# Last layer: the final sum and norm inside the expert stage

## The edit

In the last layer the stage for the final sum and norm is gone; its work stands at the end of the expert stage. The gate values are computed earlier and are brought into block order by a second set of one-hot products (`gate_hot`, `gate_ps`). VectorE takes each down product out of PSUM times gate and `GA` (ScalarE copied it before), so that the stored rows need only be added. The trunk rows are loaded into the weight buffers `w1[2]` and `w3[2]` as these come free, the gathered rows go to the other weight buffers, all sixteen gathers without a wait between them. In both layers the wait for the last stores stands behind the overflow loop, and the loop takes six blocks a step (five steps for 30 blocks, ten before).

```diff
-TRIO = 3
+TRIO = 6
...
+    LAST = layer == DEPTH - 1
+    H0 = 1 if LAST else 0
...
+            xf = [quarter((w1, w3)[t // 4][2], t) for t in range(n)]
+            ya = [quarter(w1[t // 4], t) for t in range(n)]
+            yb = [quarter(w3[t // 4], t) for t in range(n)]
...
             def _(sp):
+                if LAST:
+                    for w, free, r0 in ((w1, w1_free, CTX), (w3, w3_free, CTX + 4 * P)):
+                        sp.wait_ge(free, NE + 1)
+                        sp.dma_start(w[2]..., rows(net.x, r0, 4 * P)...).then_inc(xf_in, 16)
...
             def _(pool):
+                    if LAST and k == 1:
+                        pool.wait_ge(gate_ps, 1)
...
                 overflow(pool, extra)
+                if LAST:
+                    pool.wait_ge(all_stored, 1)
+                    for t in range(n):
+                        for j, y in enumerate((ya, yb)):
+                            pool.indirect_dma_start(y[t], None, net.ye, ...net.row[:, t0 + t, j:j + 1]...
+                                                    ).then_inc(y_in[t], 16)
...
             def _(act):
+                    act.dma_start(GA[:], net.mod[layer][0][5 * D:6 * D].partition_broadcast(P)).then_inc(c_in, 16)
+                    act.dma_start(gain[:], ins["g_final"].partition_broadcast(P)).then_inc(c_in, 16)
...
-                    act.activation(yo[b][:], ps[:, DN:DN + 2, :], ACT.Copy).then_inc(y_done, 1)
+                    if not LAST:
+                        act.activation(yo[b][:], ps[:, DN:DN + 2, :], ACT.Copy).then_inc(y_done, 1)
                     act.wait_ge(y_done, k + 1)
                     act.dma_start(rows(net.ye, row0), yo[b][:]).then_inc(done, 16)
...
-                for b in range(2):
-                    act.wait_ge(stored[b], 16 * ((K + 1 - b) // 2))
...
                 overflow(act, extra)
+                for b in range(2):
+                    act.wait_ge(stored[b], 16 * ((K + 1 - b) // 2))
+                if LAST:
+                    act.sem_inc(all_stored, 1)
+                    for t in range(n):
+                        s = stat[t % 2]
+                        act.wait_ge(summed, t + 1)
+                        act.activation(flat, ya[t], ACT.Square, accum_out=s[:, 0:1]).then_inc(sq_done, 1)
+                        act.wait_ge(var_done, t + 1)
+                        act.activation(s[:, 2:3], s[:, 1:2], ACT.Sqrt).then_inc(root_done, 1)
+                        if t > 0:
+                            store_row(t - 1)
+                    store_row(n - 1)
...
             def _(dve):
+                if LAST:
+                    gate_values()
                 dve.wait_ge(novT_ps, 1)
...
+                def weighted(k, b, gate):
+                    dve.wait_ge(down, k + 1)
+                    dve.scalar_tensor_tensor(yo[b]..., ps[:, DN:DN + 2, :], gate, GA..., ALU.mult, ALU.mult
+                                             ).then_inc(y_done, 1)
...
                 turn_x(0)
                 for k in range(K):
                     gated(k)
                     if k + 1 < K:
                         turn_x(k + 1)
+                    if LAST and k > 0:
+                        put_row(k - 1)
+                if LAST:
+                    put_row(K - 1)
...
+                def add_rows(t):
+                    if t == 0:
+                        dve.wait_ge(xf_in, 32)
+                    dve.wait_ge(y_in[t], 32)
+                    dve.tensor_tensor(ya[t], ya[t], yb[t], ALU.add)
+                    dve.drain()
+                    dve.tensor_tensor(ya[t], ya[t], xf[t], ALU.add).then_inc(summed, 1)
+
+                def norm_row(t):
+                    s = stat[t % 2]
+                    dve.wait_ge(root_done, t + 1)
+                    dve.reciprocal(s[:, 3:4], s[:, 2:3])
+                    dve.drain()
+                    dve.scalar_tensor_tensor(xf[t], ya[t], s[:, 3:4], gain[:], ALU.mult, ALU.mult).then_inc(o_done, 1)
...
-def combine_phase(nc, net, ps, layer):
...
```

More of the change, by code:

```diff
@@ L2296, in expert_phase @@
         over = xT[:].rearrange("p t n -> p (t n)")[0:1, 0:OVER * NE].rearrange("p (a b) -> p a b", b=NE)
-        in_block = lambda i: xg[i // DT][:, (i % DT) * P:(i % DT + 1) * P]
+        in_block = lambda i: xg[H0 + i // DT][:, (i % DT) * P:(i % DT + 1) * P]
+        if LAST:
+            GA, gain = sb("GA", [P, D]), sb("gain", [P, D])
+            gates, ov_gate = sb("gates", [P, NB]), sb("ov_gate", [P, 1])
+            stat = [sb(f"stat{b}", [P, 4]) for b in range(2)]
+            quarter = lambda w, t: w[:, 2 * (t % 4):2 * (t % 4) + 2, :].rearrange("p a f -> p (a f)")
+            xf = [quarter((w1, w3)[t // 4][2], t) for t in range(n)]
+            ya = [quarter(w1[t // 4], t) for t in range(n)]
+            yb = [quarter(w3[t // 4], t) for t in range(n)]
+            flat = xT[:].rearrange("p t n -> p (t n)")
+            gate_block = lambda i: yo[1][:, i * 64:i * 64 + NB]
+        c_in, gate_hot, gate_ps, all_stored, xf_in = (
+            sem(s) for s in ("c_in", "gate_hot", "gate_ps", "all_stored", "xf_in"))
+        y_in = [sem(f"y_in{t}") for t in range(n if LAST else 0)]
+        summed, sq_done, var_done, root_done, o_done, out_stored = (
+            sem(s) for s in ("summed", "sq_done", "var_done", "root_done", "o_done", "out_stored"))
         of_block = lambda i: yo[i // 16][:, (i % 16) * 64:(i % 16) * 64 + NB]
@@ L2372, in _ @@
                 load_out(NE - 1, (NE - 1) % 3)
+                if LAST:
+                    for w, free, r0 in ((w1, w1_free, CTX), (w3, w3_free, CTX + 4 * P)):
+                        sp.wait_ge(free, NE + 1)
+                        sp.dma_start(w[2][:].rearrange("p t f -> p (t f)").rearrange("p (a d) -> p a d", d=D),
+                                     rows(net.x, r0, 4 * P).rearrange("(a p) d -> p a d", p=P)).then_inc(xf_in, 16)
                 sp.wait_ge(w1_free, NE + 3)
@@ L2406, in _ @@
                 overflow(pool, extra)
+                if LAST:
+                    pool.wait_ge(all_stored, 1)
+                    for t in range(n):
+                        for j, y in enumerate((ya, yb)):
+                            pool.indirect_dma_start(y[t], None, net.ye,
+                                                    bass.IndirectOffsetOnAxis(net.row[:, t0 + t, j:j + 1], 0)
+                                                    ).then_inc(y_in[t], 16)
             @block.scalar
             def _(act):
+                if LAST:
+                    act.dma_start(GA[:], net.mod[layer][0][5 * D:6 * D].partition_broadcast(P)).then_inc(c_in, 16)
+                    act.dma_start(gain[:], ins["g_final"].partition_broadcast(P)).then_inc(c_in, 16)
                 act.wait_ge(diff_done, 1)
@@ L2439, in _ @@
                     if k > 0:
-                        if k > 2:
+                        if k > 2 and not LAST:
                             act.wait_ge(stored[(k - 1) % 2], 16 * ((k - 1) // 2))
                         store(k - 1, (k - 1) * P, (k - 1) % 2, w2_free, done_in(k - 1), stored[(k - 1) % 2])
-                for b in range(2):
-                    act.wait_ge(stored[b], 16 * ((K + 1 - b) // 2))
+                act.sem_inc(act_step, 1)
                 def extra(i):
+                    if not LAST:
+                        act.wait_ge(stored[0], 16 * ((K + 1) // 2))
                     sigmoid(i + K, 0)
@@ L2453, in _, with store_row @@
                 overflow(act, extra)
+                for b in range(2):
+                    act.wait_ge(stored[b], 16 * ((K + 1 - b) // 2))
+                if LAST:
+                    act.sem_inc(all_stored, 1)
+                    def store_row(t):
+                        act.wait_ge(o_done, t + 1)
+                        act.dma_start(rows(net.out[0], t * P), xf[t]).then_inc(out_stored, 16)
+                    for t in range(n):
[7 more added lines that the diff above has]
+                    store_row(n - 1)
+                    act.wait_ge(out_stored, 16 * n)
             @block.vector
@@ L2550, in _, with gate_values @@
                 dve.sem_inc(nov_done, 1)
+                def gate_values():
+                    dve.wait_ge(exp_done, 1)
+                    dve.tensor_reduce(top[:, 0, T], ex[:, 1, T, 0:NG], AX.X, ALU.add)
+                    dve.tensor_scalar(top[:, 1, T], ex[:, 1, T, NG], 1.0, None, ALU.add)
+                    dve.drain()
+                    dve.tensor_tensor(top[:, 2, T], top[:, 0, T], top[:, 1, T], ALU.mult)
+                    dve.drain()
+                    dve.reciprocal(top[:, 3, T], top[:, 2, T])
+                    dve.drain()
+                    dve.tensor_copy(net.gate[:, T, 0], top[:, 3, T])
+                    dve.tensor_tensor(net.gate[:, T, 1], top[:, 3, T], ex[:, 1, T, NG], ALU.mult)
+                    dve.drain()
+                if LAST:
+                    gate_values()
                 dve.wait_ge(novT_ps, 1)
@@ L2585, in _ @@
                     m = min(DT, 2 * n - i)
```

(77 more changed lines are left out.)

## What the kernel has to compute

```python
def expert_block(args):
    rows, e = args
    xb = t_pad[rows]
    h = jax.nn.silu(xb @ w1[e]) * (xb @ w3[e])
    return h @ w2[e]

y_rows = lax.map(expert_block, ...)
y_rows = y_rows.reshape(n_rows, d) * row_gate[:, None].astype(t.dtype)
out = jnp.zeros((n_tok + 1, d), t.dtype).at[row_tok].add(y_rows)
...
x = x + ga2 * out          # the gated residual (latent rows)
...
return rms_norm(x, g_final)
```

## Baseline

| | |
|---|---|
| median of three runs | 4762.15 us (4761.56 to 4767.82) |
| profiled execution, its own time | 4760.44 us |
| its span | 4758.6 us |
| PE busy in the span | 4037.3 us (85%) |
| DVE busy in the span | 2174.2 us (46%) |
| DMA, mean over the span | 195 GB/s |
| expert blocks of layer 1, 4250 to 4350 us | PE 88% busy, DVE 8%, DMA share 0.94, 393 GB/s |
| 4660 to 4677 us (last blocks) | PE 82% busy, DMA share 0.08 |
| 4677 to 4688 us | no engine busy, DMA share 0.13 |
| 4688 to 4758 us (final sum and norm) | PE idle; DMA share 0.93 at first, 0.38 at the end |

### One profiled run, no edit

The page is one execution under the profiler, slowest core; times in us unless marked ns, Lnnn a source line. Parts: engine busy times, 40 slices in busy tenths (PEclk is TensorE's granted clock), DMA queues, the critical chain, the costliest instruction groups (busy, mean ns, idle before and its releaser), DMA issues. The chain is left out here.

```text
span 4758.6 us, 90001 instructions
## 1 busy us (share of the span) xinstructions
PE 4037.3 (85%) x38594; PEld 2387.5 (50%) x38594; DVE 2174.2 (46%) x2888; ACT 1195.0 (25%) x1971; POOL 509.4 (11%) x522
## 2 busy tenths in 40 slices
PE   4997979979999795999959979799689979588892
PEld 1443536658888353444324445466578865333340
DVE  1566337756666543111116754477466655310014
ACT  0221127732322110000012211377223222000001
POOL 0232310001000100000003423100000000000001
PEclk7999969989999897999979989899799989699996
DMA  8466440023232755998977764400322223688995
GB/s 337 145 193 204 135 112 22 25 89 117 92 119 71 283 232 227 401 404 354 395 312 210 225 199 139 103 26 18 125 60 65 86 94 126 258 369 364 403 427 227
DMA packets 250854, 927.52 MB, mean 195 GB/s; under 512 B 36916, under 2 KB 100340, under 8 KB 221824
## 3 DMA queue, kind: packets, MB, share of 16 engines
q1 hardware_dynamic: 204312, 751.07, 42.4%
q0 software_dynamic: 28704, 117.20, 8.6%
q10 hardware_dynamic: 17480, 53.95, 2.9%
HBM read 717.07 MB, written 165.77 MB: 186 GB/s over the span
## 5 line engine op out<-in xcount | busy, mean ns | idle before, releaser
L855 PE MATMUL ps<-w,hT 128*128 128x480 f32 (+3 forms) x2240 | 874.7, 550 | 1.4 <-ACT hT L641 1.4
L2693 PE MATMUL ps<-w,xT 128*32 128x512 f32 (+2 forms) x3104 | 674.2, 618 | 69.6 <-DMA w<-in_e_w 64.6
L855 PEld LDWEIGHTS ps<-w,hT 128*128 128x128 f32 x2240 | 430.9, 196 | 424.4 <-issue 401.4
L2636 DVE TENSOR_TENSOR sg<-sg,ps 128x512 f32<-128x512 f32 x46 | 31.6, 688 | 981.6 <-ACT sg L2424 981.6
L2693 PEld LDWEIGHTS ps<-w,xT 128*32 128x32 f32 (+2 forms) x3104 | 239.9, 138 | 465.2 <-issue 452.4
L1167 DVE TENSOR_REDUCE nm<-ps 128x1 f32<-128x1280 f32 (+1 forms) x216 | 295.9, 1370 | 136.3 <-PE ps L1258 136.3
L2693 PE MATMUL ps<-w,hT 128*32 128x512 f32 (+2 forms) x1552 | 324.9, 594 | 3.5 <-ACT hT L2415 3.5
L1258 PE MATMUL ps<-KT,qs 32*128 32x512 f32 (+3 forms) x1200 | 281.4, 586 | 49.8 <-DMA ident<-in_k_ident 23.5
L1125 ACT ACTIVATE work<-ps,nm 128x1280 f32<-128x1280 f32 (+1 forms) x216 | 265.8, 1231 | 96.6 <-DVE nm L1167 92.4
L2169 PE MATMUL ps<-w_out,yT 128*128 128x512 f32 x576 | 257.1, 605 | 14.8 <-ACT yT L2009 14.8
L619 ACT ACTIVATE po<-ps 128x480 f32<-128x480 f32 (+3 forms) x140 | 75.0, 538 | 623.1 <-PE ps L855 617.3
(11 more groups left out here) (332 smaller groups left out, 5322.9 us busy)
## 6 DMA issues: line engine op xcount, KB each, us to landing
w<-in_e_w SPq DMA_DIRECT2D x192, 2048.0 KB, 20.2
wt<-in_w_mod SPq DMA_DIRECT2D x8, 3072.0 KB, 24.8
w_mod<-in_w_mod POOLq DMA_DIRECT2D x3, 8192.0 KB, 30.3
s_ye<-yo ACTq DMA_DIRECT2D x46, 512.0 KB, 10.7
w<-in_w_in SPq DMA_DIRECT2D x12, 1920.0 KB, 16.1
ra<-s_scan SPq DMA_DIRECT2D x160, 128.0 KB, 2.8
kb<-s_scan SPq DMA_DIRECT2D x160, 128.0 KB, 2.9
s_ye<-zero POOLq DMA_DIRECT2D x68, 256.0 KB, 3.4
```

The source lines that it names most:

```text
L855: mm = pe.matmul(ps[:, c, a - c0:b - c0], hT[i % 2][:, t, :], w[:, c, t, a - c0:b - c0], start=(t == 0), stop=(t == DT - 1))
L2693: mm = pe.matmul(ps[lo:hi, bank, :], xs[:, t, lo:hi], w[p % 3][:, t, cols], start=(t == 0), stop=(t == nt - 1), skip_group_check=len(tiles ...
```

## On the chip

Run time went down by 0.71%.

The changed kernel took 4730.69 us (median of four runs, 4721.79 to 4738.70) against 4763.47 us before: a ratio of 0.9929 with a 95% interval of 0.9908 to 0.9951, or 32.8 us less. The profiled execution is the slowest of the four (4738.70 us, span 4736.8), so its trace is read stage by stage.

| stretch | before, us | after, us | difference, us |
|---|---|---|---|
| start to the last expert product of layer 0 (not touched) | 2434.13 | 2441.12 | +6.99 |
| from there to the next stage's first product | 34.67 | 31.50 | -3.17 |
| from there to the first product of layer 1's expert stage (not touched) | 1616.64 | 1617.27 | +0.63 |
| layer 1's expert stage, first to last product | 590.30 | 596.90 | +6.60 |
| the tail: last product to the end of the span | 82.9 | 50.0 | -32.9 |

A forecast was written before the change was run, and what follows sets the result against it. Behind the last expert block a chain, not an engine's total, was taken as the bound, with VectorE limiting the tiles. Gains of 16 + 5 + 7 + 3 + 4 less 2 gave 33 us: 4728 us, range 4714 to 4744.

The forecast's parts named there:

- Three operations of a tile replaced by one, 16 us: Final tiles on VectorE: gate multiply, gate multiply-add and gain multiply give way to one plain add, 2.03 us a tile saved.
- The stall for a trunk load, 5 us: Final sum: trunk rows loaded under the last expert blocks, while DMA engines are nearly idle, remove about 5 us of stall.
- The first gather 7 us sooner and landing 3 us quicker: Behind the last expert store: first gather starts near 4681, 7 us sooner, and lands perhaps 3 us quicker without 2.5 MB of loads.
- The end of layer 0, 4 us: First layer's expert stage: the same empty loop, now five steps behind the store's flight, was given 4 us of gain.
- Costs of 2 us: Expert stage: about 1 us of gate arithmetic before the block table, 0.3 us for slower last evictions, and small waits.
- The risk that was named: Expert blocks: eviction on VectorE makes TensorE wait 2.2 us more in each of 21; 46 us lost, 4775 us; slower: 0.02.

## Looking back

### Why the prediction was right

The forecast was 4728 us, 4714 to 4744; 4730.69 us was measured, against 4763.47 before. The main cause is that the tail behind the last expert product, where TensorE has nothing left to do, shrank from 82.9 to 50.0 us. About half of that, 17.2 us, is VectorE work taken out of the tiles: with the stages merged but the gates and the gain still applied to the gathered tiles the tail was 67.3 us (4747.37 us in all). Most of the other half is the merging: with the weighting at the eviction but a separate last stage the tail was 65.3 us (4748.95 us in all), 15.2 us more than with both. In both of these kernels the skipped overflow loop already runs while the last store is in flight. That alone is worth about 4.9 us, an estimate from the gap between last store and first gather, which with a separate last stage fell from 11.52 to 6.66 us.

The mechanism was right, with one term mis-sized; that 33 us were forecast and 32.8 measured is in part luck. The stretches that the change touches add up to 29.5 us in the profiled execution, since a cost was passed over (the last point below), and the four executions of the changed kernel lie 17 us apart.

- *Three operations of a tile replaced by one, 16 us.* Right. A tile fell from 6.13 to 3.93 us. Put back alone, the operations lengthened VectorE's run from 33.2 to 51.0 us. The forecast added up mean durations (2.03 us a tile) and left out the gaps between operations, which go too; 2.2 us a tile was measured. The work itself did not vanish: the eviction does it in 1.29 us instead of ScalarE's 1.02, under the weight loads of the expert blocks, where VectorE was about 10% busy.
- *The stall for a trunk load, 5 us.* Right: VectorE's run with the same operations was 55.5 us before and 50.96 in the merged stage. In the merged stage the trunk rows are in place before the first gather lands.
- *The first gather 7 us sooner and landing 3 us quicker.* Right: the gap from the last store to the first gather fell by 7.05 us, and that from the gather to the first add by 4.1. The forecast ascribed the 7 us to the stage boundary, half of the loop's steps and the constant loads. The larger part, about 4.9 us, is the loop: nearly all of it left the path, since its five steps now end 0.3 us behind the landing of the store. The gather that the first add waits for lands in 5.59 us instead of 9.80. In the merged stage no constants and trunk rows are loaded beside it; with the old operations in the merged stage it took 5.28 us, with the new ones in a separate stage, beside those loads, 9.28. That these loads are the reason is likely, but no run left them out alone.
- *The end of layer 0, 4 us.* Right: 3.2 us in the changed kernel's trace, and 4.3 to 4.8 us in the traces of the three other kernels whose loop takes six blocks a step. Before, the skipped loop began when the last store had landed; now it runs during the flight.
- *Costs of 2 us.* This term was mis-sized: 6.6 us in layer 1's expert stage, and 0.65 us in the tail for the slower last eviction and the end. The forecast counted the gate arithmetic, the slower eviction and small waits. The gate arithmetic cost TensorE nothing: its first expert product started 37.3 us into the stage, 37.6 before. What the forecast passed over is the wait of the second gather for the gate products. Two gathers of 512 KB that used to land under the first weight loads and while that queue was paused came into the next weight loads instead; the ninth weight load landed 4.5 us later relative to the first, and TensorE waited for it. Without that wait the ninth load was back within 0.5 us, and about 4 of the 6.6 us came back. The rest, 2.4 us, is again waiting for weights (59.2 us in all against 56.7), and it arises behind the second block. Whether it is scatter stays open: with ScalarE's copy back and no gather held, the 26th weight load was 2.2 us late as well (counted from the issue of the first), and the last one 0.6 us early.

Why a late gather can't be made good: from there on the stage is bound by the weight stream, and a delay of the stream is kept to the end. The DMA views around that place show it (GB/s in slices of 1.75 us, both from 3.5 us ahead of the first weight load), before, from 4090.1 us on:

```profile
GB/s 0 0 140 300 431 440 440 431 412 435 431 412 440 440 449 421 393 393 398 213 241 412 463 417 405 459 410 431 440 412 449 421 440 393 454 417 419 433 431 431
```

and in the changed kernel, from 4094.5 us on:

```profile
GB/s 0 0 159 281 431 412 426 431 449 412 431 440 449 412 421 431 403 302 21 288 335 349 339 386 466 403 405 428 426 421 449 431 440 405 440 398 445 433 431 440
```

The pause of the weight queue is the slice with 21 GB/s; before, gathers landed in it, and its slices still show 213 and 241. Behind it follow four slices at 288 to 349 GB/s. Later the slices lie mostly between 400 and 450 GB/s, and the stream has nothing left to catch up with. The Trainium skill, "DMA: Bandwidth & Descriptors", section "Where 436 GB/s comes from", gives 435.2 GB/s as the ceiling of the ports. The trace agrees: the full slices scatter around that (386 to 466), and over stretches of 40 to 50 us near the end of the stage the kernel before moved 427 to 429 GB/s.

The risk that was named, TensorE held up in every block by the eviction behind VectorE's other work, did not come: with the eviction on VectorE and the gathers free the expert products span 592.7 us, with ScalarE's copy 589.7, which would leave about 0.14 us for each of 21 blocks.

### What to carry to other kernels

Work behind the last product costs its full duration, here 17.8 us for three operations in place of one on each of eight tiles. The same work in an eviction of a stage that waits for its loads cost about 0.14 us a block, so factors that act on each row by itself belong there. A tail that gets faster soon waits for its next input: the weighting at the eviction with a separate last stage left 9.9 us of waits for trunk loads, and only loading ahead into buffers that had come free took them away. A loop that does nothing in the end still costs its steps; put it where a transfer is in flight anyway. When a preparation borrows buffers, see which transfer has to wait for them: borrowed gather buffers held two gathers back by about 5 us, and that cost about 4 us of a stage bound by its loads.

When two parts of a change are run alone and their gains add up to the whole, look whether both contain the same third part: here they did, and the sum agreed only because another loss stood against it.

### What the runs showed of the hardware

A step of the skipped loop, two compare-and-branches and two register operations, took ScalarE 0.44 us; ten of them were 4.4 us on the path. Half a step of the loop with three blocks a step, at the end of layer 1 (chain that ended last: start us, us, what; L2343 is a compare-and-branch, L2342 a register operation, and the other half is alike):

```profile
4683.64 0.05 ACTq L2343
4683.69 0.11 issue
4683.80 0.04 ACTq L2342
4683.84 0.03 issue
```

A compare-and-branch took 0.04 to 0.05 us, and the next instruction began 0.11 us behind its end. The Trainium skill, "Advanced Engine Details and Errata", section "Control Flow Timing", gives about 108 ns for a compare-and-branch. From its start to the next instruction's it was 0.16 us here, so that the two make up 0.32 of the step's 0.44 us. At the end of layer 1 the step took 0.58 us, and the first one 0.87, in all four profiles of kernels with six blocks a step, but 0.43 us at the end of layer 0 with six as well; why is open. With three blocks a step it took 0.44 us there again, so that six a step saved 1.3 us and not 2.9.

Stages with identical work moved by some microseconds from run to run: the kernel before ranged over 18.6 us in 17 runs. A difference of 4 us, like that of the held gathers, could be read only from a stage's own stretch in the trace.
